# Attention score products issued twice into the same banks

### What is the reference?

```python
kg = gather(k_all, idx).astype(f32)
vg = gather(v_all, idx).astype(f32)
qg = q.astype(f32).reshape(B, Q, ATT_KV_HEADS, ATT_HEADS // ATT_KV_HEADS, ATT_HD)
s = jnp.einsum('bqgrd,bqkgd->bqgrk', qg, kg) * (ATT_HD ** -0.5)
dist = jnp.abs(q_pos[None, :, None] - sel_pos).astype(f32)
s = s - slopes[None, None, :, :, None] * dist[:, :, None, None, :]
s = jnp.where(sel_ok[:, :, None, None, :], s, -jnp.inf)
p = jax.nn.softmax(s, axis=-1)
o = jnp.einsum('bqgrk,bqkgd->bqgrd', p, vg)
```

### What was edited?

The pair's two products are issued, and then the same two are issued again, with the same operands, into the same banks. Each starts its bank anew. The semaphore that VectorE waits for is raised by the second issue only.

```diff
             def pair_scores(p):
 
                 ti, r = tile_of(p), p % PER_KV
                 t0, nq, nk, _ = TILES[ti]
                 if p:
                     pe.wait_ge(s_biased, 2 * p)
-                for kv in range(KV_HEADS):
-                    rows = slice(HD * kv, HD * kv + HD)
-                    keys = kT_sample[rows, :] if ti == SAMPLE else z[rows, AK, 0:nk]
-                    pe.matmul(aux[0:nq, kv, 0:nk], z[rows, AQ + r, t0:t0 + nq], keys, start=True, stop=True).then_inc(s_made, 1)
+                for turn_of in range(2):
+                    for kv in range(KV_HEADS):
+                        rows = slice(HD * kv, HD * kv + HD)
+                        keys = kT_sample[rows, :] if ti == SAMPLE else z[rows, AK, 0:nk]
+                        ins = pe.matmul(aux[0:nq, kv, 0:nk], z[rows, AQ + r, t0:t0 + nq], keys, start=True, stop=True)
+                        if turn_of == 1:
+                            ins.then_inc(s_made, 1)
```

### What did one profiled run look like?

One profiled execution on the slowest core, in us unless ns is written; L12 is line 12 of the kernel. 1 busy time (PEld: TensorE's weight loads), 2 busy tenths in 40 slices (PEclk: granted clock), 3 DMA queues, 4 the chain that ended last, 5 costly groups with the idle time before them and its releaser, 6 DMA issues. The chain is left out here.

```text
span 1324.6 us, 23133 instructions
## 1 busy us (share of the span) xinstructions
PE 1241.8 (94%) x8987; PEld 1161.3 (88%) x8987; DVE 719.5 (54%) x1074; ACT 342.8 (26%) x532; POOL 434.3 (33%) x203
## 2 busy tenths in 40 slices
PE   6899999999999978999988887979999999999995
PEld 1599999999999967899966665969999999999995
DVE  3688888888563267588744435783232332322214
ACT  3422212122111134342233443142212212111111
POOL 0234443334334323143241100414333343333432
PEclk9899999999999978799989986989999999999998
DMA  9244444544442324021200010212222222223222
GB/s 379 108 160 163 168 160 158 174 155 151 141 142 85 87 95 152 32 80 64 71 32 2 1 41 0 80 48 80 81 92 80 79 79 79 77 75 88 79 85 81
DMA packets 39155, 132.08 MB, mean 100 GB/s; under 512 B 4724, under 2 KB 5892, under 8 KB 37700
## 3 DMA queue, kind: packets, MB, share of 16 engines
q1 hardware_dynamic: 39108, 131.43, 29.7%
HBM read 128.05 MB, written 3.36 MB: 99 GB/s over the span
## 5 line engine op out<-in xcount | busy, mean ns | idle before, releaser
L390 POOL TENSOR_TENSOR w_lo<-raw,w_hi 128x1024 fp32r<-128x1024 f32 (+2 forms) x182 | 408.7, 2246 | 808.7 <-ACT w_hi L469 808.7
L469 ACT ACTIVATE w_hi<-raw 128x1024 fp32r<-128x1024 f32 (+2 forms) x182 | 175.8, 966 | 807.5 <-PE acc L729 770.5
L729 PE MATMUL acc<-h_hi,w_hi 128*128 128x288 f32 x1760 | 379.2, 297 | 1.4 <-POOL w_lo L390 1.4
L729 PE MATMUL acc<-h_hi,w_lo 128*128 128x288 f32 x1760 | 378.6, 297 | 0.0
L729 PE MATMUL acc<-h_lo,w_hi 128*128 128x288 f32 x1760 | 378.3, 297 | 0.0
L729 PEld LDWEIGHTS acc<-h_hi,w_hi 128*128 128x128 f32 x1760 | 285.0, 190 | 4.3 <-issue 2.4
L729 PEld LDWEIGHTS acc<-h_hi,w_lo 128*128 128x128 f32 x1760 | 285.4, 190 | 0.0
L729 PEld LDWEIGHTS acc<-h_lo,w_hi 128*128 128x128 f32 x1760 | 285.1, 190 | 0.0
L1160 DVE CUSTOM_DVE_ANT_0 aux<-ada,cond_all 128x1024 f32<-128x1024 f32 x112 | 186.4, 1665 | 21.2 <-DMA ada<-w_ada_rows_in 15.3
L729 PE MATMUL acc<-g_lo,w_hi 128*128 128x288 f32 x704 | 150.8, 296 | 0.0
L729 PE MATMUL acc<-g_hi,w_lo 128*128 128x288 f32 x704 | 150.8, 296 | 0.0
(11 more groups left out here) (182 smaller groups left out, 948.1 us busy)
## 6 DMA issues: line engine op xcount, KB each, us to landing
ada<-w_ada_rows_in SPq DMA_DIRECT2D x56, 512.0 KB, 3.3
raw<-w_gate_in SPq DMA_DIRECT2D x44, 512.0 KB, 3.3
raw<-w_up_in SPq DMA_DIRECT2D x44, 512.0 KB, 3.2
raw<-w_down_in SPq DMA_DIRECT2D x32, 384.0 KB, 3.2
raw<-w_in_in SPq DMA_DIRECT2D x22, 512.0 KB, 3.2
raw<-w_down_in SPq DMA_DIRECT2D x32, 320.0 KB, 2.9
ada_units<-w_ada_units_in SPq DMA_DIRECT2D x8, 1024.0 KB, 16.3
raw<-w_out_in SPq DMA_DIRECT2D x8, 512.0 KB, 3.3
```

Of the source, the lines that this page charges most:

```text
L390: pool.tensor_tensor(w_lo[:, slot, 0:nk, :], raw[:, slot, 0:nk, :], w_hi[:, slot, 0:nk, :].bitcast(F32), ALU.subtract).then_inc(split, 1)
L469: act.activation(w_hi[:, slot, 0:nk, :], raw[:, slot, 0:nk, :], ACT.Copy).then_inc(rounded, 1)
L729: ins = pe.matmul(acc[:, 2 * b + half, 0:HALF], w[:, slot, n, :], a[:, k, HALF * half:HALF * (half + 1)], start=first and n == 0 and m == ...
```

### How fast was the old version?

| | |
|---|---|
| time, median of 3 | 1328.38 us (1328.12 to 1345.81) |
| profiled execution, its own time | 1326.54 us |
| profiled execution, span | 1324.6 us |
| TensorE busy, matmul / weight load | 1241.8 / 1161.3 us |
| VectorE / ScalarE / GpSimd busy | 719.5 / 342.8 / 434.3 us |
| mean granted TensorE clock | 0.959 |
| score products (line 1014) busy, matmul | 16.56 us from 671 to 794 us |

### What did the forecast say?

TensorE, in program order with short waits for ScalarE, was taken as nearest to a limit in the mixer. Added columns gave 10.5 us, slack and lower clock roughly cancelling, so about +10 us: 1338 us, range 1330 to 1345.

### Faster or slower?

Run time went up by 0.81%.

The changed kernel takes 1339.92 us (median), the kernel before 1328.15 us beside it. The ratio is 1.0081 with a 95% interval from 1.0069 to 1.0093, which is 10.8 us (9.2 to 12.4). The ratio leaves out executions in the slow state, one of the change with 3079.58 us among them, which the medians still hold. The profiled execution took 1340.35 us, with a span of 1338.4 us and a mean granted clock of 0.960 (0.959 before).

What follows compares the result with a forecast made beforehand.

Steps and rivals of the forecast that it cites:

- The sum: Twenty mixer score pairs, issued twice on TensorE, add 0.21 us per 128 keys, 10.5 us; about +10 us overall, 1338 us.
- the fixed part: 0.2 us of each score pair's time in the chain, looking like fill and hand-over, taken not to repeat with the second issue.
- The other sum: Mixer score pairs add 14.5 us instead of 10.5 us if the fixed part of each pair repeats as well.
- A longer issue and a later signal: In the mixer, both TensorE's longer issue and the later score signal to VectorE were said to push the same chain.
- Slack and low clock: Short waits and the reciprocal near 796 us hide 1 to 3 us; pairs at lower clock cost 1 or 2 us more.
- The way to end not slower: Extra products hold TensorE's clock from 780 to 815 us, giving back 8 or 9 us, about 1330 us; held unlikely.

### Why was the prediction right?

**The main cause.** The change costs 10.8 us because the second issue's columns take 10.7 us of TensorE time on the chain that sets the kernel's time. They stand ahead of transposes that ScalarE waits for, and TensorE in turn waits for ScalarE, so they push back the end of that wait. With a third issue in each pair, at the same mean clock as the kernel before, the span grew by 21.6 us, 10.8 per issue. With throw-away products in TensorE's waits, and between executions of the same clock, the change cost 10.5 us, while a second issue of only 32 keys, with as many instructions and the same signal, cost 1.4 us.

**The sum.** I forecast 0.21 us for every 128 keys of every pair, 10.5 us, with the fixed part paid once: about +10 us, 1338 us. The pairs grew by 0.43, 0.65, 0.86 and 0.53 us for 256, 384, 512 and 320 keys. With half of 0.43 for 128 keys that is 4 x (0.215 + 0.43 + 0.65 + 0.86 + 0.53) = 10.7 us, and 10.8 us was measured. The other sum, with the fixed part paid again (14.5 us), is ruled out by the same growths.

**A longer issue and a later signal.** I wrote that both push the same chain. Only the longer issue does. The chain that ended last runs from the scores along TensorE's own order to its transposes, over ScalarE, and back; VectorE's reading of the scores is not in it, and in the two tiles at full clock TensorE never waits for VectorE, before or after. With the second issue moved behind the signal, half of its products stood between those transposes and TensorE's wait for ScalarE: that wait shrank from 1.75 to 0.26 us in one tile, and they cost nothing. The other half stood ahead of the transposes, and the tile paid for them in full, 1.48 us. With VectorE's reading alone delayed by up to 0.92 us, by throw-away copies, the same tile grew by 1.13 us, and the kernel by 5.0 us at the same clock; but in that tile TensorE waited 1.10 us for VectorE's later state updates, which the copies push back, and for nothing that hangs on the scores. In the change itself the columns leave the wait for ScalarE as long as it was (1.75 us in both traces), so nothing hides them.

**Slack and low clock, taken to cancel.** I expected slack to hide 1 to 3 us and pairs at lower clock to cost 1 or 2 us more. In the full-clock tiles nothing was hidden: they grew by 2.58 and 3.42 us, where the columns are 2.58 and 3.44. In the first two tiles the profiled execution lost 5.6 us beyond the columns, with a clock of 0.71 against 0.87, more than I had put down. In the sample tile the profiled pair shows only +0.12 us between its last mark and the normalisation, where 4 x 0.53 = 2.1 us were added; but the clock fell there for about 7 us before (0.78 from 771 to 781 us, 0.88 from 781 to 791) and about 3.5 us after (0.94 and 0.89 over the next twenty), so I can't tell slack from clock in that tile. That the two terms cancel was not shown. The total came out because the mean clock of the change's executions (0.956 to 0.961 in 40 of 44) stayed near that of the kernel before (0.959 where it was profiled). Nothing in my argument secured that, and so it was partly luck.

**The way to end not slower.** I held it possible, but unlikely, that the extra products keep the clock up and give 8 or 9 us back. They did not: the mean clock went from 0.959 to 0.960 over the span, and from 0.89 to 0.87 in the mixer, and the half-clock stretch before the output projection moved from 800 to 815 us to 815 to 830 us. But the clock moved more in other kernels than I gave it credit for. With the extra products placed behind the signal, the mixer's clock was 0.91, and the kernel took what it took before (ratio 1.0001, 0.996 to 1.0042) with 9.9 us of added columns, half of them hidden in the waits. With a second issue of 32 keys alone it was 0.77, and that kernel cost 16 us (2 to 30).

### What carries over to other kernels?

On an in-order engine, price added work by where it stands. Ahead of the instruction whose result a later wait of the same engine hangs on, it costs its full length, and the wait stays as long as it was; between that instruction and the wait, it first fills the wait. Which instruction that is has to be read from the chain: here it was the transposes, not the scores whose signal had been moved. A run that delays another engine by extra work also delays what that engine does next, so look at which wait grew before reading its time. And before a small difference is put down to an instruction, compare the clock of the stretch in both traces, or compare executions of the same clock: here an addition worth 1.4 us measured as 16 us without that.

### What did the runs show of the hardware?

A pair of score products issued again into the same banks costs 0.215 us per 128 columns and no second fixed part, even with a fresh start of the bank and with its weights loaded again. That holds for the widths of the change, 128 to 512 columns. A second issue of 32 columns took 0.14 us a pair (0.77, 0.99 and 1.20 us with it, 0.63, 0.84 and 1.06 without), where 0.05 would be the columns' share.

TensorE's clock in the mixer has the two levels 1.2 and 2.4 GHz, which show as 0.50 and 1.00. In the kernel before it fell between 776.5 and 777 us, behind the wait of 1.96 us that ended at 773.90. In the change, in the kernel with three issues and in the one whose VectorE reading was delayed, it fell within 3 us of the end of the same wait (1.96 or 1.97 us). Where that wait was filled, it stayed at 1.00: from 770 to 800 us with the issue moved behind the signal, from 720 to 790 us in the kernel before with throw-away products. The wait of 1.75 us that ended at 746.29 was not followed by a fall, and the change with throw-away products still had 0.88 from 776 to 790 us, so this is not the whole rule. The same kernel can go either way: with those products, executions of the change took 1335.5 to 1336.8 us at 0.962 or 0.963 and 1346.1 to 1346.2 us at 0.953. The Trainium skill, "TensorE: Matmul & The Clock Gate", Part 1 (The HAM clock gate), says that the throttled level is the default and that activity releases it, and that the number of slow products at the start of a kernel differs between runs. These rows agree that runs of one kernel differ, here in the middle of the kernel; that the throttled level is the default is not something that they show.

Why the kernel whose VectorE reading was delayed (mean clock 0.945 to 0.958 over the span) and the one with a second issue of 32 keys (0.941 to 0.951) lose the clock so much more often than the full second issue (0.956 to 0.961 in 40 of 44 executions) was not found out. The throw-away products in the waits brought both back to 0.961 or more, the first in nine executions out of ten and the other in five out of ten. So the waits have a part in it, but they are not the whole of it.
